# The last state product of a gated delta rule in the pause ahead of the FFN, and six smaller moves in the same kernel

**Profiler page.** How to read it: one execution, slowest core, us unless ns; L and a number is a source line. 1 busy time by engine, 2 the same in 40 slices (tenths; PEclk the granted TensorE clock), 3 DMA queues, 4 the chain that set the end, 5 groups by cost and what they waited for, 6 DMA issues and landing times.

```text
span 489.5 us, 10041 instructions; the slowest of 8 cores (484.1 to 489.5 us)
## 1 busy us (share of the span) xinstructions
PE 472.9 (97%) x4135; PEld 440.2 (90%) x4135; DVE 237.1 (48%) x539; ACT 174.0 (36%) x372; POOL 110.3 (23%) x161
## 2 busy tenths in 40 slices
PE   6999999999999999999999999999989999999994
PEld 6998999999999986479798999999989999999994
DVE  2688797788825898674123655432153121120002
ACT  3677645435398333429172122130023000010101
POOL 0485033555554900400000000014220000000002
PEclk9899999999999999999899999999999999999998
DMA  7996400023367853446574212279968899999981
GB/s 185 327 300 233 154 1 1 3 72 105 125 217 221 269 199 91 152 151 186 137 257 132 88 44 88 87 213 300 294 228 289 274 303 285 288 309 260 293 281 44
DMA packets 26621, 91.62 MB, mean 187 GB/s; under 512 B 3496, under 2 KB 4540, under 8 KB 25808
## 3 DMA queue, kind: packets, MB, share of 16 engines
q1 hardware_dynamic: 26576, 90.98, 58.7%
HBM read 88.61 MB, written 2.42 MB: 186 GB/s over the span
## 4 chain that ended last, share of the span: by engine, by line
PE 83%; DVE 10%; ACT 2%; DMA 2%; issue 1%; POOL 1%; SPq 0%; ACTq 0%; POOLq 0%; DVEq 0%
PE psum L509 50%; PE psum L629 13%; PE psum L514 7%; DVE z L1476 2%; DMA kvw<-in_kvw 2%; PE psum L912 1%; DVE z L1474 1%; DVE hpre L1447 1%; PE psum L578 1%; ACT z L1030 1%; PE psum L653 1%; PE psum L873 1%; PE psum L885 1%; PE psum L840 1%; POOL z L1931 1%
## 5 line engine op out<-in xcount | busy, mean ns | idle before, releaser
L509 PE MATMUL psum<-hlast,ring 128*128 128x132 f32 (+2 forms) x672 | 88.0, 286 | 0.0
L509 PEld LDWEIGHTS psum<-hlast,ring 128*128 128x128 f32 x672 | 81.6, 191 | 3.7 <-issue 1.3
L509 PE MATMUL psum<-vb,ring 128*128 128x132 f32 x672 | 75.9, 276 | 0.0
L509 PEld LDWEIGHTS psum<-vb,ring 128*128 128x128 f32 x672 | 75.8, 190 | 0.0
L1476 DVE SCALAR_TENSOR_TENSOR z<-psum,vec,z 128x256 f32<-128x256 f32 x96 | 46.5, 484 | 3.4
L1028 ACT ACT_TABLE_LOAD x25 | 32.1, 1283 | 28.0 <-DVE lnk L1484 8.2
L509 PE MATMUL psum<-at,ring 128*128 128x132 f32 x352 | 39.8, 276 | 0.0
L509 PEld LDWEIGHTS psum<-at,ring 128*128 128x128 f32 x352 | 39.7, 190 | 0.0
L629 PE MATMUL psum<-x_lo,w_hi 128*128 128x260 f32 (+1 forms) x272 | 37.7, 283 | 0.0
L1820 DVE TENSOR_TENSOR big<-psum,rb 128x264 f32<-128x264 f32 x22 | 9.4, 432 | 58.2 <-PE psum L509 56.9
L629 PEld LDWEIGHTS psum<-x_lo,w_hi 128*128 128x128 f32 x272 | 35.1, 188 | 0.3
(11 more groups left out here) (384 smaller groups left out, 798.4 us busy)
## 6 DMA issues: line engine op xcount, KB each, us to landing
ring<-in_wp SPq DMA_DIRECT2D x130, 512.0 KB, 5.3
at<-in_xt SPq DMA_DIRECT2D x7, 512.0 KB, 11.7
ring<-in_wp SPq DMA_DIRECT2D x8, 384.0 KB, 5.2
hpre<-in_xw SPq DMA_DIRECT2D x2, 1040.0 KB, 15.3
kvw<-in_kvw SPq DMA_DIRECT2D x2, 1024.0 KB, 13.5
kvw<-in_kvw SPq DMA_DIRECT2D x3, 512.0 KB, 17.2
hlast<-in_xw SPq DMA_DIRECT2D x1, 1056.0 KB, 7.2
hpre<-in_xw SPq DMA_DIRECT2D x2, 520.0 KB, 9.0
```

The source lines that it names most:

```text
L509: mm = pe.matmul(out, ring[:, a % RING, P * b:P * b + P], rhs(k0 + i), start=(k0 + i == 0), stop=(k0 + i == last - 1))
```

**Starting point.**

| | before |
|---|---|
| time, median of 2 executions | 490.78 us (490.33 to 491.23) |
| the profiled execution: its own time | 491.58 us |
| its span on the slowest core | 489.5 us (the cores: 484.1 to 489.5 us) |
| TensorE busy | 472.9 us, 97% of the span |
| VectorE, ScalarE, GpSimd busy | 237.1, 174.0, 110.3 us |
| moved by DMA | 91.62 MB, 187 GB/s over the span |

**Task.**

```python
def step(S, inp):                       # gated delta rule, one chunk
    q_i, k_i, u_i, w_i, qk_i, g_i = inp
    v_new = u_i - w_i @ S
    o_i = (q_i * exp(g_i)) @ S + qk_i @ v_new
    S = S * exp(g_last) + (k_i * exp(g_last - g_i)).T @ v_new
    return S, o_i
...
def _sink_softmax(logits, sink):        # window attention
    p = softmax(concatenate([logits, sink]))
    return p[..., :-1]
...
def _layer(x, ...):
    h = _rms_norm(x, p['ln_mix_pre'])
    qa, ka, va, qkvb, bb, ab, zb, qc, gates = split(h @ p['w_in'])
    oa = swa_fn(qa, ka, va)
    ob, new_conv, new_rec = _gdn_branch(qkvb, bb, ab, zb, ...)   # new_rec is an output
    oc = _mem_attend(qc, mem_k, mem_v)
    mix = sum(sigmoid(gates) * (branches @ w_branch)) @ p['w_out']
    x = x + _rms_norm(mix, p['ln_mix_post'])
    h = _rms_norm(x, p['ln_ffn_pre'])
    gt, uf = split(h @ p['w_ffn_in'])
    f = (silu(gt) * uf) @ p['w_ffn_out']
    return x + _rms_norm(f, p['ln_ffn_post'])
```

**Patch.**

- The last state product (`sp` of chunk 7) moves from the end of the recurrence to between the first norm and the FFN; VectorE's decay and sum for it move behind its work for FFN unit 4, and the store of the state moves to a later place in the weight stream.
- In the recurrence's first chunk `y5`, `kd`, `x5` and the gate panel are ordered anew, and `x5` stands ahead of the panel.
- The transposes of the context scores (`ct`) come one gate panel later, the gate panel that stood behind them is ahead of them, and ScalarE does that gate's sigmoid in `expand`.
- The small transposition `bt` of block 1 comes behind the first product of block 1.
- The scaling of the eight heads' scores is split 6 (VectorE) to 2 (GpSimd) instead of 4 to 4.
- The last feature row of the result is done by VectorE instead of GpSimd.
- Each load of the key and value weights has a contiguous tensor of its own in HBM, and the second of them is issued ahead of the constants.

```diff
-    s += kv(0, 7) + [("bt", 1), ("st", 5), ("rr", 2), ("dg", 2)]
-    s += kv(1, 0) + [("conv", 0, 1)] + kv(1, 1) + [("dm", 2), ("st", 6)] + kv(1, 2) + [("xn", 2), ("st", 7), ("st", 8), ("rr", 3)] + kv(1, 3)
+    s += kv(0, 7) + [("st", 5), ("rr", 2), ("dg", 2)]
+
+    s += kv(1, 0) + [("bt", 1), ("conv", 0, 1)] + kv(1, 1) + [("dm", 2), ("st", 6)] + kv(1, 2) + [("xn", 2), ("st", 7), ("st", 8), ("rr", 3)] + kv(1, 3)
...
-    s += [("cs", 0), ("cs", 1), ("av", 3), ("csoft",), ("dprep",)] + g() + [("da1",)] + g() + [("ct", 0), ("dx",), ("ct", 1)] + g() + [("expand",)] + g() + [("cv", 0)] + g()
+    s += [("cs", 0), ("cs", 1), ("av", 3), ("csoft",), ("dprep",)] + g() + [("da1",)] + g(2) + [("ct", 0), ("dx",), ("ct", 1), ("expand",)] + g() + [("cv", 0)] + g()
...
         panel = next(take)
         s += [("ks", t - 1)] * before + [("yw", t)] + ([("half", *panel[1:])] if now else [panel])
-        s += [("un", t - 1)] * before + [("kd", t)] * now + [("y5", t + 1)] * more + (g() + [("o",)] if t == NT else [])
-        s += [("sp", t - 1)] * before + ([("x5", t + 1)] * more + [panel] if before else [panel, ("x5", 1)]) * now
+        s += [("un", t - 1)] * before + ([("kd", t), ("y5", t + 1)][:1 + more] if before else [("y5", 1), ("kd", 0)]) * now + (g() + [("o",)] if t == NT else [])
+        s += [("sp", t - 1)] * (0 < t < NT) + ([("x5", t + 1)] * more + [panel]) * now
     s += [("upac", 0), ("on", 0), ("upac", 1), ("on", 1)] + [("upac", m) for m in range(2, KT)]
-    s += [("upb", i) for i in range(4)] + [("out", i) for i in range(4)] + [("post", 0), ("pre", 0), ("ffn", 0), ("ffn", 1), ("pre", 1)]
+    s += [("upb", i) for i in range(4)] + [("out", i) for i in range(4)] + [("post", 0), ("sp", NT - 1), ("pre", 0), ("ffn", 0), ("ffn", 1), ("pre", 1)]
     s += [("ffn", f) for f in range(2, NF)] + [("fo", i) for i in range(4)] + [("post", 1)]
...
         def kv_weights(f0, f1, landed):
-            sp.dma_start(kvw[:, f0:f1], io["kvw"][:, f0:f1]).then_inc(sem[landed], 16)
+            sp.dma_start(kvw[:, f0:f1], io[f"kvw{f0}"]).then_inc(sem[landed], 16)
 
         sp.dma_start(vec[:], io["vec"]).then_inc(sem["v_in"], 16)
         for k, half_in, landed in ((0, "x_in0", "kv0a"), (4, "x_in0b", "kv0b")):
             sp.dma_start(x_raw[:, k:k + 4], io["xw0"][:, k:k + 4]).then_inc(sem[half_in], 16)
-            sp.dma_start(kvw[:, 0, k:k + 4], io["kvw"][:, 0, k:k + 4]).then_inc(sem[landed], 16)
+            sp.dma_start(kvw[:, 0, k:k + 4], io[f"kvw0{k}"]).then_inc(sem[landed], 16)
+        kv_weights(1, 2, "kv1")
         sp.dma_start(kc[:, 0:K_FIRST], io["k_const"][:, 0:K_FIRST]).then_inc(sem["k_in"], 16)
-        kv_weights(1, 2, "kv1")
         sp.dma_start(wba[:], io["wba"]).then_inc(sem["wba_in"], 16)
         kv_weights(2, 4, "kv2")
         token_rows(2)
...
-        keys_at, mem_at, state_at = first["gate", 1, 1] + RING, first["gate", 2, 2] + RING, first["upac", 2] + RING
+        keys_at, mem_at, state_at = first["gate", 1, 1] + RING, first["gate", 2, 2] + RING, first["ffn", 6] + RING
...
         store("o_y", yb[:, 0:4], io["o_y"][:, 0:4])
         sp.wait_ge(sem["y_out"], 2)
-        sp.wait_ge(sem["x1_pool"], 1)
         store("o_y", yb[:, 4:], io["o_y"][:, 4:])
         sp.wait_ge(sem["st"], 16 * stores)
...
             elif kind == "expand":
+                wait("at_mm", 6)
+                unit_ready(act, ("gate", 0))
+                fn(ACT.Sigmoid, gates[:, 0], group(("gate", 0), 3), unit_out(("gate", 0))[0])
                 wait("wc_ok", 1)
                 wait("wz_ok", 3)
-            elif kind == "gate" and arg[1] == 2:
+            elif kind == "gate" and arg[1] == 2 and arg[0] > 0:
                 key = ("gate", arg[0])
-                if arg[0] == 0:
-                    wait("at_mm", 6)
                 if arg[0] == 6:
                     wait("av_mm", 6)
                 unit_ready(act, key)
@@ -1401,6 +1401,19 @@
...
+
+        def decay(t):
+            if t > 0:
+                wait("ks_mm", t)
+                wait("s_ok", t)
+            if t == NT - 1:
+                wait("o_mm", 1)
+            wait("wz_ok", 4)
+            own(TT(S[:], S[:], column(egl, t), ALU.mult))
+
+        def add_state(t):
+            wait("sp_mm", t + 1)
+            to(TT(S[:], S[:], heads(psum[:, 7, :]), ALU.add), "s_ok")
 
...
@@ -1612,7 +1625,7 @@
                 wait("as_m", 5)
                 to(dve.reciprocal(asm[:, 7], asm[:, 6]), "as_m")
                 wait("as_m", 6)
-                to(TT(sA[:, 0:4], sA[:, 0:4], bc(asm[:, 7, 0:4], P, 4, 2 * WIN), ALU.mult), "as_n")
+                to(TT(sA[:, 0:6], sA[:, 0:6], bc(asm[:, 7, 0:6], P, 6, 2 * WIN), ALU.mult), "as_n")
...
@@ -1741,22 +1754,10 @@
                 to(TT(at[:, t], heads(psum[:, 7, :]), column(bke, t), ALU.mult), "ks_d")
                 wait("ks_d", t)
                 to(TT(vb[:, t], vb[:, t], at[:, t], ALU.subtract), "r_ok")
-            elif kind == "un" and arg[0] < NT - 1 or step == ("sp", NT - 1):
-                t = arg[0]
-                if t > 0:
-                    wait("ks_mm", t)
-                    wait("s_ok", t)
-                if t == NT - 1:
-                    wait("o_mm", 1)
-                wait("wz_ok", 4)
-                own(TT(S[:], S[:], column(egl, t), ALU.mult))
-                if t == NT - 1:
-                    wait("sp_mm", NT)
-                    to(TT(S[:], S[:], heads(psum[:, 7, :]), ALU.add), "s_ok")
-            elif kind == "sp":
-                t = arg[0]
-                wait("sp_mm", t + 1)
-                to(TT(S[:], S[:], heads(psum[:, 7, :]), ALU.add), "s_ok")
+            elif kind == "un" and arg[0] < NT - 1:
+                decay(arg[0])
+            elif kind == "sp" and arg[0] < NT - 1:
+                add_state(arg[0])
...
             elif kind == "post":
 
                 wait("pr_ok", 3)
-                for ks in (slice(0, 4), slice(4, 7)):
-                    wait("pg_ok", 11 if ks.start else 10)
+                for ks in (slice(0, 4), slice(4, 8)):
+                    wait("pg_ok", 12 if ks.start else 10)
                     own(TT(yb[:, ks], yb[:, ks], rep(rb[:, 0:R], P, ks.stop - ks.start, R), ALU.mult))
                     to(TT(yb[:, ks], x1[:, ks], yb[:, ks], ALU.add), "y_out")
...
                 to(TT(sgt[:, f % 2], both, rep(rb[:, 0:R], P, 2, R), ALU.mult), unit_out(step)[0])
                 if f > 0:
                     ffn_out(f - 1)
+                if f == 4:
+
+                    decay(NT - 1)
+                    add_state(NT - 1)
...
             elif kind == "asoft":
                 wait("as_m", 6)
-                to(pool.tensor_tensor(sA[:, 4:8], sA[:, 4:8], bc(asm[:, 7, 4:8], P, 4, 2 * WIN), ALU.mult), "as_n")
+                to(pool.tensor_tensor(sA[:, 6:8], sA[:, 6:8], bc(asm[:, 7, 6:8], P, 2, 2 * WIN), ALU.mult), "as_n")
...
-            elif kind == "post":
-                if arg[0] == 1:
-                    wait("pr_ok", 3)
-                    wait("pg_ok", 12)
-                    own(pool.tensor_tensor(yb[:, 7], yb[:, 7], rb[:, 0:R], ALU.mult))
-                    to(pool.tensor_tensor(yb[:, 7], x1[:, 7], yb[:, 7], ALU.add), "x1_pool")
...
-    shared = {"wp": stream, "wba": wba, "kvw": kvw, "vec": np.ascontiguousarray(vec.astype(f32, copy=False)),
+    shared = {"wp": stream, "wba": wba, "vec": np.ascontiguousarray(vec.astype(f32, copy=False)),
+    shared |= {f"kvw0{k}": np.ascontiguousarray(kvw[:, 0, k:k + 4]) for k in (0, 4)}
+    shared |= {f"kvw{f0}": np.ascontiguousarray(kvw[:, f0:f1]) for f0, f1 in ((1, 2), (2, 4), (4, 6), (6, 7), (7, 8))}
```

**Outcome.** New time over old: 0.993, so faster.

| | before | after |
|---|---|---|
| median | 491.16 us (16 executions) | 487.75 us (17 executions) |
| ratio to before | | 0.993, 95% interval 0.991 to 0.9949 |
| profiled execution: its own time, span of its slowest core | 491.58, 489.5 us | 486.68, 484.7 us |
| TensorE busy on that core | 472.9 us | 471.8 us |

The kernel became faster by 0.7%, 3.4 us. The experiments further down ran on another chip, whose mean granted clock was 0.92 to 0.94 and on which the kernel before takes 521.24 us, so each is compared with the kernel before on that chip, and its stretches with those of cores that ran them at full clock. Ratios, their intervals and mean spans leave out executions in which the cores of one die ran slower at a lower clock, and medians are over all executions, so a ratio needn't be the quotient of two medians.

The account below looks back on a forecast made before the run. TensorE, busy for almost the whole span, was taken to bound the kernel; terms of 0.9 + 0.7 + 0.8 + 0.6 + 0.2 + 0.4 = 3.6 us off 490.8 gave 487.2 us, range 485.2 to 489.3.

Parts of the forecast that it names:

- last state product into the pause: End of the recurrence: the product, 0.89 us on the chain, fits TensorE's 1.8 us wait ahead of the FFN; minus 0.9 us.
- first recurrence chunk: Recurrence start: a panel goes ahead of the 0.9 us wait for copies, which still queue behind another; minus 0.7 us.
- context transposes behind another gate panel: Transposes of context scores, which wait 0.8 us for VectorE, get a gate panel in front; minus 0.8 us.
- score scaling 6 to 2: Scaling of heads' scores: GpSimd's 2.87 us about halves, VectorE takes half more; TensorE's whole wait goes, minus 0.6 us.
- small transposition behind a product: Block 1, L607: the 0.7 us wait goes, mostly given back waiting for GpSimd's low rows; minus 0.2 us.
- loads, and the result by VectorE: First matmuls may come a little forward, the result ends about when it did; minus 0.4 us together, an estimate.
- strongest way to the other side: FFN: the later state store collides with the dense weight stream, TensorE waits for weights, ending near 492 us.

**Why the forecast came out, and which of its terms were off.**

The forecast was 487.2 us, and 487.75 was measured. The main cause of the gain is the new order of the work, which takes waits and one product off TensorE's dense stretch. On the second chip, with the order alone changed and the loads as before, the mean span of the eight cores fell by 2.6 us from 515.3 (standard error 0.3), and the time was 0.9943 of the kernel before (0.9911 to 0.9975); with the loads alone changed the mean span was the same (0.1 us less, standard error 0.3) and the time was 1.001 (0.9974 to 1.0046). In the traces before and after, the stretches in which the order differs sum up to 2.9 us, the same on every core within a few hundredths.

That the two times lie so close is partly luck. The terms of the forecast add up to 3.6 us, but what the stretches show of them to 2.9, since three terms were counted too high, one too low, and the loads brought nothing. The measured gain, 3.4 us with an interval of 2.5 to 4.4, is too wide to tell 2.9 from 3.6.

| term | forecast | stretch of the traces |
|---|---|---|
| last state product into the pause | -0.9 us | -0.89 |
| first recurrence chunk | -0.7 | -0.59 |
| context transposes behind another gate panel | -0.8 | -0.98 |
| score scaling 6 to 2 | -0.6 | -0.33 |
| small transposition behind a product | -0.2 | +0.06 |
| loads, and the result by VectorE | -0.4 | -0.14 at the end; nothing that could be told from the loads |

- **State product: right.** The forecast was that it leaves the dense stretch, where it cost 0.89 us, and fits into the wait of 1.8 us ahead of the FFN. With the product alone put back, the recurrence took 63.65 us instead of 62.76, and TensorE's wait ahead of the FFN 1.8 us instead of 0.9. The pause had room for it because its inputs were ready and nobody waits for its result soon. The prediction's strongest way to the other side, that the later store collides with the FFN's weight stream, didn't come: the FFN takes 120.57 us in both kernels.
- **First chunk and context transposes: right in kind.** In both the forecast puts a gate panel ahead of a product that waits. In the chunk the wait fell from 0.9 to 0.2 us and the stretch by 0.59. The 0.2 that remain are VectorE's copies, which queue behind another of its instructions, as was forecast. The transposes won 0.98 us, a little more than their wait of 0.8. TensorE's weight loads had stood idle ahead of them for 0.95 us in the kernel before; that the difference comes from there was not tested, and neither of the two moves has a run of its own.
- **Score scaling: the term that was mis-sized.** It was taken that GpSimd needs half the time for half the heads, which would have cleared the whole wait of 0.6 us. It needed 2.54 us for two heads instead of 2.87 for four. With VectorE's part held back until GpSimd was done, GpSimd took 1.04 us, so beside VectorE it stands still. In the kernel before, GpSimd's four heads ended 1.75 us after VectorE's, which makes about 0.9 for two; VectorE's 1.76 us for six heads, less the 0.11 by which it started earlier, and then this 0.9 make 2.55. With the 1.04 of two heads alone it would be 2.7. Two heads moved to VectorE cost it 0.53 us (1.76 instead of 1.23) and take about 0.86 off GpSimd, so they save only the difference, 0.33 us. The Trainium skill says, in "SBUF — State Buffer" under "Who interferes with whom", that a VectorE instruction with two inputs in SBUF contends with a GpSimd instruction that reads SBUF, and that the one issued second is blocked. The traces agree, with 2.54 us against 1.04 for GpSimd, and 3.40 against 1.76 for VectorE when a GpSimd copy had started first.
- **Small transposition: seen, but counted too high.** The forecast was that most of its wait of 0.7 us comes back at the product put in front of it, and that 0.2 us are left. The wait went, but the product put in front waited 0.8 us for the low rows from GpSimd; the stretch got longer by 0.06. The wait was only a stop on the way: the low rows come from a chain of VectorE's normalization, ScalarE's rounding and GpSimd's difference, and that chain did not get shorter.
- **Loads: the estimate had no row under it.** The forecast gave the loads and the result by VectorE 0.4 us together. The kernel with only the loads changed gains nothing that can be measured. On the slowest cores the halves of the first weights landed 8.5 us after their issue instead of 9.6 after the change, but on the second chip it was 7.6 us with the new order and the loads as before, and 8.7 with only the loads changed. The first normalization product of block 1 starts at 29.9 us in the mean over the cores instead of 30.0, and the cores spread from 28 to 32 us.
- **Result by VectorE: about as forecast.** It was to end about when it did, and the end came 0.14 us sooner. VectorE's four products and sums of the result took 2.95 us from start to end beside GpSimd's, and 2.81 us with GpSimd's row added to them: a sum of 528 columns took 0.85 us before and 0.71 after. It may be the same standing still as in the score scaling; no run tests that.

**What to carry to other kernels.**

Look for work that nobody waits for, and put it where the bounding engine waits anyway: the dense stretch then gets shorter by its own time, as by the 0.89 us here. A wait removed by a new order is worth what the next wait on the same chain leaves, so follow the waiting input back to its source before counting it. The products of this kernel that read both inputs from SBUF and were split between VectorE and GpSimd ran one after the other (2.54 us for GpSimd's part beside VectorE's, 1.04 alone), so count the sum of the two, not the longer one.

**What the runs showed of the hardware.**

TensorE's granted clock fell to half, the level of 1.2 GHz, on some cores and not on others, at the same place in the order. This is the view of stretches of the changed kernel's slowest core (stretch, its length, busy time of TensorE, its weight loads, VectorE, ScalarE and GpSimd, granted clock, DMA share, GB/s):

```profile
234.00:236.00 2.00, 2.00 (x18) 1.93 (x16) 0.00 (x0) 0.00 (x0) 0.00 (x0) 1.00 0.47 152
236.00:238.00 2.00, 2.00 (x13) 1.40 (x13) 0.17 (x1) 0.21 (x1) 0.00 (x0) 0.99 0.75 248
238.00:240.00 2.00, 2.00 (x6) 0.60 (x4) 0.23 (x1) 0.00 (x0) 0.00 (x0) 0.50 0.00 0
240.00:242.00 2.00, 2.00 (x13) 2.00 (x13) 1.14 (x2) 0.81 (x1) 0.00 (x0) 0.66 0.00 0
242.00:244.00 2.00, 2.00 (x16) 1.75 (x16) 0.00 (x0) 1.99 (x8) 0.00 (x0) 1.00 0.30 39
```

Ahead of the fall TensorE did decode products of a few columns. The stretch from the context values to the decode's last product takes 27.18 us without the fall and 28.8 with it. In the profiles 5 of 8 cores had it before and 1 of 8 after. On the second chip 2 of 8 had it with only the loads changed, and 5, 6 and 3 of 8 in the three kernels with the new order, which have the same steps there, so these runs show no effect of the change on it. How many cores met it in the other executions of the kernel before on the first chip is not known, so a part of the measured 3.4 us may come from there. The slowest core of the kernel before had such a fall at the start as well, behind its wait of 2.8 us for the first weights:

```profile
10.00:12.00 2.00, 1.25 (x10) 1.28 (x11) 1.63 (x4) 1.57 (x2) 0.00 (x0) 1.00 0.94 283
12.00:14.00 2.00, 2.00 (x8) 1.70 (x7) 1.21 (x4) 1.25 (x3) 0.00 (x0) 0.51 1.08 342
14.00:16.00 2.00, 2.00 (x8) 1.58 (x8) 1.70 (x4) 1.37 (x3) 0.00 (x0) 0.64 0.95 301
```

Its eight records of L578 took 3.20 us there, where the changed kernel's slowest core needed 1.75 for them at full clock. Such a fall cost its core 1.6 us at the one place and about 1.5 us at the other, more than any one move of this change brought (0.98 us at most), and the slowest core sets the time.
